# Sparse attention of the mixer stages: three TensorE steps of neighbouring pairs put into one group

**Profile.** The page is one execution under the profiler, slowest core; times in us unless marked ns, Lnnn a source line. Parts: engine busy times, 40 slices in busy tenths (PEclk is TensorE's granted clock), DMA queues, the critical chain, the costliest instruction groups (busy, mean ns, idle before and its releaser), DMA issues.

```text
span 3497.7 us, 48782 instructions
## 1 busy us (share of the span) xinstructions
PE 3415.6 (98%) x18760; PEld 2832.7 (81%) x18760; DVE 1509.5 (43%) x2315; ACT 820.6 (23%) x1463; POOL 2520.0 (72%) x2220
## 2 busy tenths in 40 slices
PE   7999989999999999999999999999999999999998
PEld 6887978887988888888888887877778787777876
DVE  5553463111311133444356114265756436575643
ACT  1110233120211122232234111032323222232322
POOL 7998787888788867666665888856566785655675
PEclk9999999999999999999999999999999999999999
DMA  5553222322233222212221332222222222222222
GB/s 183 186 185 123 82 85 85 96 93 89 85 103 99 88 95 85 73 61 73 73 65 57 96 96 93 88 90 67 61 73 67 79 91 80 63 67 76 63 83 73
DMA packets 322428, 312.09 MB, mean 89 GB/s; under 512 B 11568, under 2 KB 306128, under 8 KB 322000
## 3 DMA queue, kind: packets, MB, share of 16 engines
q1 hardware_dynamic: 304928, 277.91, 25.6%
q10 hardware_dynamic: 17328, 31.78, 2.8%
HBM read 307.56 MB, written 2.10 MB: 89 GB/s over the span
## 4 chain that ended last, share of the span: by engine, by line
PE 49%; issue 26%; POOL 21%; DVE 3%; ACT 1%; POOLq 0%; DMA 0%; SPq 0%; DVEq 0%
PE ps L1862 23%; POOL wh L346 14%; POOL wl L350 7%; PE ps L384 5%; PE ps L1533 4%; PE ps L565 3%; PE ps L1905 2%; PE ps L539 1%; PE ps L2438 1%; PE ps L1396 1%; PE ps L1442 1%; PE ps L2239 1%; PE ps L872 1%; PE ps L2210 1%; PE ps L1408 1%
## 5 line engine op out<-in xcount | busy, mean ns | idle before, releaser
L346 POOL TENSOR_TENSOR wh<-w_raw,zero 128x512 fp32r<-128x512 f32 (+3 forms) x1108 | 1154.8, 1053 | 947.0 <-PE ps L1862 378.2
L350 POOL TENSOR_TENSOR wl<-w_raw,wh 128x512 fp32r<-128x512 f32 (+3 forms) x1108 | 1423.1, 1295 | 0.0
L384 PE MATMUL ps<-xh,wh 128*128 128x512 f32 x1536 | 601.1, 391 | 2.2 <-DVE xl L2762 1.2
L384 PE MATMUL ps<-xh,wl 128*128 128x512 f32 x1536 | 598.0, 389 | 0.0
L384 PE MATMUL ps<-xl,wh 128*128 128x512 f32 x1536 | 597.8, 389 | 0.0
L1862 PE MATMUL ps<-xh,wh 128*128 128x512 f32 x1040 | 431.5, 415 | 5.4 <-POOL wl L350 2.6
L1862 PE MATMUL ps<-xh,wl 128*128 128x512 f32 x1040 | 408.0, 392 | 0.0
L1862 PE MATMUL ps<-xl,wh 128*128 128x512 f32 x1040 | 407.8, 392 | 0.0
L384 PEld LDWEIGHTS ps<-xh,wh 128*128 128x128 f32 x1536 | 288.4, 188 | 64.2 <-DVE xl L2762 2.0
L384 PEld LDWEIGHTS ps<-xl,wh 128*128 128x128 f32 x1536 | 288.4, 188 | 60.3 <-issue 1.0
L384 PEld LDWEIGHTS ps<-xh,wl 128*128 128x128 f32 x1536 | 288.3, 188 | 60.0
(11 more groups left out here) (371 smaller groups left out, 6122.8 us busy)
## 6 DMA issues: line engine op xcount, KB each, us to landing
w_raw<-in_w_in SPq DMA_DIRECT2D x120, 512.0 KB, 4.1
w_raw<-in_ffn_w_gate SPq DMA_DIRECT2D x88, 512.0 KB, 4.6
w_raw<-in_ffn_w_up SPq DMA_DIRECT2D x88, 512.0 KB, 4.8
w_raw<-in_attn_w_qkv SPq DMA_DIRECT2D x72, 512.0 KB, 4.5
w_raw<-in_ffn_w_down SPq DMA_DIRECT2D x64, 512.0 KB, 3.5
ada_raw<-in_ada_w ACTq DMA_DIRECT2D x24, 512.0 KB, 3.9
stats<-in_ada_w ACTq DMA_DIRECT2D x24, 512.0 KB, 3.9
w_raw<-in_ffn_w_down SPq DMA_DIRECT2D x32, 384.0 KB, 4.0
```

Source lines behind the costliest of these rows:

```text
L346: done.append(s["w_hi"].up(pool.tensor_tensor(hi[:, parts[q]], raw[:, parts[q]], zero, ALU.subtract)))
L350: s["w_lo"].up(pool.tensor_tensor(lo[:, parts[q]], raw[:, parts[q]], hi[:, parts[q]].bitcast(F32), ALU.subtract))
L384: mm = self.nc.tensor.matmul(out, a[:, slot, w], b(t), start=start and t == order[0] and q == 0, stop=stop and t == order[-1] and q == 2)
```

**Starting point.**

- time, median of 3 runs: 3501.43 us (3500.41 to 3504.57)
- profiled execution, its own time: 3499.56 us
- its span in the profile: 3497.7 us
- PE (TensorE matmul) busy: 3415.6 us, 98%
- PEld (TensorE weight load) busy: 2832.7 us, 81%
- DVE (VectorE) busy: 1509.5 us, 43%
- ACT (ScalarE) busy: 820.6 us, 23%
- POOL (GpSimd) busy: 2520.0 us, 72%

**Reference program.**

```python
    def one_block(inp):
        qb, qib, wb, tb = inp
        s = jnp.einsum('bqhd,bsd->bqhs', qib.astype(jnp.float32), k_idx_f) * (IDX_DH ** -0.5)
        score = jnp.einsum('bqh,bqhs->bqs', wb, jax.nn.relu(s))
        visible = key_pos[None, :] <= tb[:, None]
        score = jnp.where(visible[None], score, -jnp.inf)
        _, sel = lax.top_k(score, topk)
        valid = sel <= tb[None, :, None]
        ks = jax.vmap(lambda kk, ii: kk[ii])(k, sel)
        vs = jax.vmap(lambda vv, ii: vv[ii])(v, sel)
        qg = qb.reshape(B, QB, KV, G, dh)
        logits = jnp.einsum('bqngd,bqknd->bqngk', qg, ks).astype(jnp.float32) * (dh ** -0.5)
        logits = jnp.where(valid[:, :, None, None, :], logits, -jnp.inf)
        p = jax.nn.softmax(logits, axis=-1).astype(vs.dtype)
        o = jnp.einsum('bqngk,bqknd->bqngd', p, vs)
        return o.reshape(B, QB, H * dh)
...
    for l in range(DEPTH):
...
        p = split_proj(h @ w_in[l])
```

**Patch.** On TensorE the turning of pair i-1 moves ahead of the first of the two pieces of step i, and the output moves from pair i-1 behind the second piece to pair i-2 ahead of the first; the output of the last pair stands behind the loop. ScalarE copies the turned probabilities ahead of its first piece. VectorE normalizes between its two rounds of choice where it normalized behind both.

```diff
@@ -2581,16 +2581,17 @@
         for i in range(DSA_PAIRS + 1):
             if i < DSA_PAIRS:
                 self.pe_pair_scores(pe, st, i)
+            if i:
+                self.pe_pair_turn(pe, st, i - 1)
+            if i > 1:
+                self.pe_pair_out(pe, st, i - 2)
             next(fill)
             if i == 0:
                 pe.wait_ge(s["dv_ready"].sem, st.at("dv_ready", 1))
                 self.pe_head(pe, st, 2)
                 self.pe_head(pe, st, 3)
-            else:
-                self.pe_pair_turn(pe, st, i - 1)
             next(fill)
-            if i:
-                self.pe_pair_out(pe, st, i - 1)
+        self.pe_pair_out(pe, st, DSA_PAIRS - 1)
 
         for tt in range(2):
             for l in range(-1, LEVELS):
@@ -2691,9 +2692,9 @@
         self.act_head_square(act, st, 2)
         self.act_head_square(act, st, 3)
         for i in range(DSA_PAIRS + 1):
-            next(fill)
             if i:
                 self.act_pair_turned(act, st, i - 1)
+            next(fill)
             if i < DSA_PAIRS:
                 self.act_pair_probs(act, st, i)
             if i == 0:
@@ -2810,11 +2811,13 @@
                 self.dve_dsa_gate(dve, st, i // 4 - 1)
             next(fill)
             if i < TOPK // 16:
-                self.dve_choose_rounds(dve, 3, 2)
+                self.dve_choose_rounds(dve, 3, 1)
+            if i < DSA_PAIRS:
+                self.dve_pair_norm(dve, st, i)
+            if i < TOPK // 16:
+                self.dve_choose_rounds(dve, 3, 1)
             if i == TOPK // 16:
                 self.dve_choose_biases(dve, 3)
-            if i < DSA_PAIRS:
-                self.dve_pair_norm(dve, st, i)
             if i == 0:
                 self.dve_ret_head(dve, st, 2)
                 self.dve_ret_head(dve, st, 3)
```

**After the run.** Run time stayed within half a per cent, up by 0.29%.

| | before | after |
|---|---|---|
| time, median of 8 runs each | 3500.92 us | 3512.53 us (3509.77 to 3513.07) |
| ratio to before | | 1.0029, 95% interval 1.0020 to 1.0038 |
| profiled execution, its own time | 3499.56 us | 3512.5 us |
| span | 3497.7 us | 3510.7 us |

The changed kernel is 11.6 us slower, outside the predicted range of 3495 to 3509 us. First the head of the page after: matmuls are as many as before, but they are busy for 9.4 us longer (3425.0 against 3415.6).

What follows compares the result with a forecast made beforehand. TensorE was taken to bound the pair loop (105.13 of 106 us in the second mixer's stretch). Merging at -4 us and waits at +4 us summed to 0, so 3501.5 us, no change, range 3495 to 3509.

Steps and rivals of the forecast that it cites:

- merging the interruptions: TensorE's pair loop: one interruption of projections per pair, not two, gains 0.12 us a pair, 16 pairs, two mixers: -4 us (-3 to -5).
- +4 us for waits: Turning 0 waiting for VectorE, +1.8 us a mixer, and the low rank product's pair, 0.3 us a mixer; together +4 us.
- the first turning's wait: Turning 0 waits 2.3 us for VectorE's last retention head, 0.54 of it already waited by the next piece: +1.8 us a mixer.
- The pair behind the low rank product: ScalarE's logarithms hold normalization back, ending near 3128.4, right where the turning is now wanted: 0.3 us a mixer.
- The strongest way to be slower: Scores-to-normalization latency does not fit between groups: half a microsecond of waiting at each of 32 pairs, 3517 us; slower overall 0.11.

**Why the prediction was wrong.**

The forecast's sum was -4 us for merging the interruptions and +4 us for waits, so 0; the kernel became 11.6 us slower. The main cause is in the two pair loops, which got 8.9 us longer in the profiled executions: the first turning's wait (3.9 us, which the forecast had), one more change for each pair of the form, rows by columns, in which TensorE's array is used (3.3 us, where the forecast had the gain of 4) and a fall of the clock behind the wait (1.7 us, which it did not have). So most of the miss, 7 of the 11.6 us, is that one term of the sum: -4 us forecast, +3.3 measured.

| part | us | shown by |
|---|---|---|
| the first turning waits 2.49 us in each mixer, and a later wait of 0.54 us vanishes | 3.9 | with that turning alone put back, the wait and the fall of the clock were gone and the loops 3.9 us shorter in all (1.7 of the 5.6 us came back, chiefly as a wait of the next pair's turning); the time fell 7.0 us |
| the clock fell behind that wait in the first mixer | 1.7 | 5.34 us longer loop against 3.60; granted 0.66 there and 1.00 in the second mixer |
| turning between scores and output: 1.65 us a mixer, 0.10 us a pair | 3.3 | what is left of the second mixer's loop beside the wait; with only the order of the group changed to output, scores, turning, steps with 128 keys fell from 6.84 to 6.65 us and the time by 6.0 us |
| outside the loops | 2.7 | not settled: what the medians differ by beyond the loops; in the profiled execution it lies in instructions that the change does not touch |

With the first turning put back and the order output, scores, turning together, the kernel took 3499.58 us and was equal to the one before (0.9999, 0.9990 to 1.0008), so no third cause of more than some 3 us is left beside the wait (with what it does to the clock) and the order of the group.

**The step that failed: merging two interruptions of the projections into one was to gain 0.12 us a pair, 4 us in all.** The pieces of projection did gain: in a step with 128 keys their 24 matmuls, from the first one to the next group, went from 5.82 to 5.68 us. But the forecast counted interruptions and not changes of the form. The scores use 64 rows by 128 columns, the output 128 by 64, the projections and the turning 128 by 128. Before, a pair had three changes: projection to output, output to scores, scores to projection; the turning stood among projections, shared their form and was cheap (0.79 us to the next instruction for eight blocks, 0.13 us for two). In the group of scores, turning and output, the turning is followed by the output, and a fourth change appears: 1.02 us for eight blocks, 0.37 us for two. The difference, 0.23 and 0.24 us, does not depend on the number of blocks, so it belongs to leaving the turning and not to its work. A gain of 0.14 us on the projections less 0.24 is the loss of 0.10 us that steps with 128 keys show (6.74 to 6.84 us), where the forecast had a gain of that size. With the turning last in the group, beside the projections, the eight blocks took 0.85 us, and a step with 128 keys 6.65 us: in that order the merging gains 0.05 to 0.11 us a pair, a little less than forecast.

The weight loads (PEld) show what is lost at the change. Before, those of the turning run from 3187.38, while the last projection matmul is still at work, and its own first matmul follows at 3187.61. In the changed kernel, where the turning stands between scores and output, the loads of turning and output each begin only with their first matmul (3196.00 and 3197.02):

```profile
3187.38 1.03 PEld L2224 LDWEIGHTS ps<-identity,d_pr 128*128 128x128 f32 x8
...
3196.00 0.86 PEld L2224 LDWEIGHTS ps<-identity,d_pr 128*128 128x128 f32 x8 [0.76 <-issue]
3197.02 0.90 PEld L2239 LDWEIGHTS ps<-d_pt,dv 128*64 128x64 f32 x12 [0.16 <-issue]
```

The Trainium skill, "TensorEngine Tiling (Array Packing)", Key Properties, says: "Changing tiling mode (not just tile) drains the TensorE". The trace agrees in that no weight load in these loops starts more than 0.04 us ahead of its matmul across a change of form, against 0.22 from a projection into the turning, and in that the change from turning to output costs 0.24 us; the draining itself is not seen in it.

**The wait of the first turning was right.** Moved ahead, it was to wait for VectorE's last retention head, at 2.3 us less a wait of 0.54 for each mixer; it measured 2.49 less 0.54.

**What that wait set off was missing.** Behind it, seven projection steps of the first mixer took 0.43 us in place of 0.23, at a granted clock that fell from 1.00 to 0.66 over that stretch, part of it at 1.2 GHz in place of 2.4. TensorE had stood still for 2.49 us ahead of it. In the second mixer the same wait brought no fall in this execution, but with the output ahead of the scores it did so in both mixers; with the wait gone the clock stayed at 1.00 in both. So the wait costs 1.95 us a mixer in every trace that has it, and up to about 1.7 us more.

**The pair behind the low rank product cost nothing.** The forecast gave its turning a wait of 0.3 us a mixer, because ScalarE's logarithms hold its exponentials back; its normalization ended some 0.8 us ahead of the turning that reads it, since ScalarE no longer had to wait for an earlier turning between its logarithms and the exponentials.

**The strongest way to be slower that the forecast named did not happen.** It was half a microsecond of waiting for normalized probabilities at each pair. No such wait stands in the changed kernel's list of TensorE's waits. Only when the wait of the first turning was removed did one pair a mixer wait 0.53 us for them (two pairs, 0.6 us together, with the order changed too). The sign of that alternative was right, its mechanism was not.

**What to carry to other kernels.**

Before small matmuls are gathered between large ones, write down the form (rows by columns) of each and count the changes between neighbours, not the interruptions: a step that shares the form of the large ones adds no change among them and belongs at the edge of a group, not inside it. When an instruction is moved ahead, look up every semaphore that it waits for at its new place, in the first round of a loop above all, where it may wait for work of the stage before; then add what a pause of the bounding engine may do to its clock.

**What the runs showed of the hardware that was not expected.**

- Scores of two heads, on the two halves of the array's rows, took 1.06 us to the next instruction when adjacent (512 keys); separated by turnings, each head took 1.05. The Trainium skill, "TensorEngine Tiling (Array Packing)", Key Properties, says that different tiles can work in parallel; the trace agrees.
- From a turning of eight blocks to the next instruction it takes 0.79 us if that is a projection and the turning came from one, 0.85 if the turning came from scores, and 1.02 if an output follows as well.
- The same wait of 2.49 us was followed by a fall of the granted clock (0.66) in one mixer and not in the other (1.00) of the same execution.
